# A two-layer streaming encoder on eight cores: where the first weights land, when the sample and the turned scores come, and a fourth input buffer

**Trace summary.** One profiled execution on the slowest core, in us unless ns is written; L12 is line 12 of the kernel. 1 busy time (PEld: TensorE's weight loads), 2 busy tenths in 40 slices (PEclk: granted clock), 3 DMA queues, 4 the chain that ended last, 5 costly groups with the idle time before them and its releaser, 6 DMA issues.

```text
span 3167.4 us, 57854 instructions; the slowest of 8 cores (3141.1 to 3167.4 us)
## 1 busy us (share of the span) xinstructions
PE 2875.1 (91%) x15590; PEld 1353.0 (43%) x15590; DVE 1875.3 (59%) x4137; ACT 1624.9 (51%) x3403; POOL 1458.3 (46%) x1649
## 2 busy tenths in 40 slices
PE   4678988889899999999999999999999999999997
PEld 2234434344444444444444444444444444444443
DVE  3358366387384765757574665747466575747562
ACT  1455364275364755545464654536375553636462
POOL 1246354275263644445363544536264443626362
PEclk9789999999999999999999999999999999999998
DMA  7379755597744534354554635444453634444353
GB/s 174 61 174 215 151 177 124 142 204 185 204 151 125 189 119 158 126 155 129 159 161 122 185 128 152 134 140 143 125 178 120 194 133 143 138 135 140 111 171 108
DMA packets 157022, 474.03 MB, mean 150 GB/s; under 512 B 17880, under 2 KB 20390, under 8 KB 156582
## 3 DMA queue, kind: packets, MB, share of 16 engines
q1 hardware_dynamic: 141990, 422.74, 41.9%
q0 software_dynamic: 14720, 47.59, 9.9%
HBM read 452.71 MB, written 65.12 MB: 163 GB/s over the span
## 4 chain that ended last, share of the span: by engine, by line
PE 65%; issue 9%; DVE 8%; ACT 7%; DMA 7%; POOL 3%; SPq 1%; DVEq 0%; ACTq 0%; POOLq 0%
PE psb L801 26%; PE psb L825 15%; PE psb L640 9%; PE psb L782 7%; ACT Pn L843 2%; DMA io<-x_p 2%; POOL sq L1419 1%; PE psb L677 1%; ACT L843 1%; DMA im_d<-wsF 1%; DMA wsM<-wm 1%; DVE cc L1377 1%; ACT cc L843 1%; POOL act L1419 1%; DMA wsF<-wu 1%
## 5 line engine op out<-in xcount | busy, mean ns | idle before, releaser
L801 PE MATMUL psb<-hnF,wsF 128*128 128x512 bf16 x5376 | 1221.4, 383 | 15.9 <-DVE fhalo L1383 6.8
L801 PEld LDWEIGHTS psb<-hnF,wsF 128*128 128x128 bf16 x5376 | 520.1, 98 | 652.5 <-issue 64.8
L843 ACT ACTIVATE cc<-psb,coltS 128x512 f32<-128x512 f32 x704 | 477.9, 689 | 563.5 <-PE psb L801 446.6
L825 PE MATMUL psb<-act,wsF 128*128 128x512 bf16 x2816 | 671.6, 390 | 15.5 <-DMA wsF<-wd 10.1
L1419 POOL TENSOR_TENSOR cc<-cc,ct 128x511 f32<-128x511 f32 x352 | 447.6, 1272 | 214.1 <-DVE fhalo L1383 134.1
L1419 POOL TENSOR_TENSOR act<-cc 128x512 bf16<-128x512 f32 x352 | 464.0, 1320 | 0.1
L825 PEld LDWEIGHTS psb<-act,wsF 128*128 128x128 bf16 x2816 | 274.3, 100 | 349.2 <-issue 54.7
L640 PE MATMUL psb<-hnM,wsM 128*128 128x512 bf16 x1624 | 383.7, 382 | 3.9 <-DVE hnM L1135 2.4
L1373 DVE SCALAR_TENSOR_TENSOR cc<-psb,coltS,cc 128x511 f32<-128x511 f32 x352 | 262.3, 745 | 210.6 <-ACT cc L843 210.5
L1377 DVE SCALAR_TENSOR_TENSOR cc<-psb,coltS,cc 128x510 f32<-128x510 f32 x352 | 261.2, 742 | 55.3 <-ACT ct L843 53.7
L1375 DVE SCALAR_TENSOR_TENSOR cc<-psb,coltS,cc 128x510 f32<-128x510 f32 x352 | 263.3, 748 | 37.7 <-DVE cc L1373 1.4
(11 more groups left out here) (222 smaller groups left out, 3153.8 us busy)
## 6 DMA issues: line engine op xcount, KB each, us to landing
wsF<-im_u SPq DMA_DIRECT2D x308, 512.0 KB, 4.1
wsM<-im_m SPq DMA_DIRECT2D x168, 512.0 KB, 4.1
wsF<-im_d SPq DMA_DIRECT2D x224, 352.0 KB, 3.0
wsF<-wu POOLq DMA_DIRECT2D x44, 512.0 KB, 8.8
im_u<-wsF SPq DMA_DIRECT2D x44, 512.0 KB, 8.3
y_p<-scr SPq DMA_DIRECT2D x64, 256.0 KB, 2.6
io<-x_p SPq DMA_DIRECT2D x56, 256.0 KB, 6.6
wsF<-wd POOLq DMA_DIRECT2D x32, 352.0 KB, 6.9
```

Of the source, the lines that this page charges most:

```text
L801: ins = e.matmul(b[:, p.sm * h * 256:p.sm * h * 256 + n], lhsT=wt[:, o:o + 128], rhs=p.hnF[:, k, 0:n], start=k == 0, stop=k == 7)
L825: ins = e.matmul(b[:, 0:n], lhsT=wt[:, k * 128:(k + 1) * 128], rhs=p.act[:, half * HK + k, 0:n], start=half == 0 and k == 0, stop=half == ...
L843: return self.e.activation(out=out, in_=in_, func=func, **kw)
```

**Starting point.**

- Median of 3 runs: 3159.98 us
- Profiled execution: 3168.97 us, span 3167.4 us on the slowest core (3141.1 to 3167.4)
- TensorE busy: 2875.1 us, 91%
- VectorE, ScalarE, GpSimd busy: 59%, 51%, 46%
- DMA engines' busy share, 50 to 100 us and 100 to 150 us: 0.47 and 0.35
- DMA share, 200 to 250, 250 to 300 and 650 to 700 us: 0.89, 0.92 and 0.98
- TensorE busy, first four stretches of 50 us: 17.56, 34.88, 33.26, 29.73 us
- TensorE granted clock, the same stretches: 1.00, 0.85, 0.77, 0.70
- One input piece, issue to landing: 6.6 us (median of 56)
- One up-weight tile cast, issue to landing: 8.8 us (median of 44)

**Task.**

```python
def trunk_layer(x, lp, pos0, past):
    h = rmsnorm(x, lp['g_mix'])
    z = h @ lp['w_in']                                   # 1024 -> 2048
    q, k, v, c_b, c_c, c_h, g_u, g_v, p_in = jnp.split(z, split_points(), axis=-1)
    q, k = partial_rope(q, pos), partial_rope(k, pos)
    # o_attn: sliding-window attention with sinks (prompt, or sample on cached rows)
    zc, conv_state = causal_dwconv(c_c * c_h, conv_past, lp['conv_w'])
    o_conv = c_b * zc
    # o_gmlp: u * (W_s LN(v) + b);  o_pool: trailing means 2/4/8/16 minus the token, per-group linear
    x = x + jnp.concatenate([o_attn, o_conv, o_gmlp, o_pool], axis=-1) @ lp['w_out']
    up = rmsnorm(x, lp['g_ffn']) @ lp['w_up']            # 1024 -> 5632
    up, ffn_state = causal_dwconv(up, ffn_past, lp['ffn_conv_w'])
    gate, val = jnp.split(up, 2, axis=-1)
    return x + (jax.nn.silu(gate) * val) @ lp['w_down'], states   # 2816 -> 1024
# twice (2 layers), then a final rmsnorm; for x_prompt (16, 2048, 1024) and x_sample (8, 32, 1024)
```

**Patch.** The last five mixer tiles of part 0 (k = 7 to 11) no longer pass through the ring of three: they are cast into the prompt's activation buffer `act`, which the first feed-forward network fills later, and GpSimd sends them together in slot j = 8, with the three small constants that it sent in its setup before. Where sample and prompt run in the same feed-forward stage, the sample's up block comes one slot behind the prompt's, and the fetch of the next up tile is issued behind both. The turn of the softmax scores (a transpose by matmul) comes a slot later, at the slot's head. The input ring has four buffers. ScalarE waits for the constants `colt` at its first norm and not in its setup. The first fetches of the feed-forward weights, the sample's second norm and some stores move to other slots.

```diff
 def slot_up(self, s, j, mp, fp, op):
         if fp:
-            self.f_load(s, j + 3)
-            for p in fp[::-1] if j else fp:
-                self.up(p, j)
+            if len(fp) > 1:
+                if j:
+                    self.up(fp[1], j - 1)
+                self.up(fp[0], j)
+                self.f_load(s, j + 3)
+            else:
+                self.f_load(s, j + 3)
+                self.up(fp[0], j)
...
+        if s == 0 and j == 8:
+            self.first_tiles()
...
         if j == 14:
-            self.m_load(s, 3 if s else 7)
+            self.m_load(s, 3)
...
 def slot_down(self, s, d, mp, fp):
         if mp and d == 14:
             self.norm_sum(mp[0], "F", 3)
-            self.norm_rs(mp[0], "F")
+            for k in range(4 * len(mp) - 4):
+                self.norm_sum(mp[1], "F", k)
+            for p in mp:
+                self.norm_rs(p, "F")
         if mp and d == 15:
-            self.norm_hn_all(mp[0], "F")
+            for p in mp:
+                self.norm_hn_all(p, "F")
+        if mp and 2 <= d < 6:
+            self.turn(mp[0], d - 2)
         if mp and 1 <= d < 5:
             self.scores(mp[0], d - 1)
...
         if fp:
+            if d == 0 and len(fp) > 1:
+                self.up(fp[1], NJ - 1)
...
-        if 1 <= d < 5:
-            self.turn(main, d - 1)
...
+        if s == 0 and d in (2, 4):
+            self.f_load(1, d // 2 - 1)
...
             if s == 0:
-                for t in range(3):
-                    self.f_load(1, t)
+                self.f_load(1, 2)
...
-        if d == 15 and both:
+        if d == 13 and both:
             for k in range(4):
                 self.norm_sq(mp[1], "F", k)
-                self.norm_sum(mp[1], "F", k)
-            self.norm_rs(mp[1], "F")
-            self.norm_hn_all(mp[1], "F")
...
 class ScalarE(Engine):
-    def setup(self):
-        self.e.wait_ge(*self.s.ld_const.at("colt"))
-
...
     def norm_rs(self, p, kind):
+        if p.i == 0 and p.x == 0 and kind == "M":
+            e.wait_ge(*s.ld_const.at("colt"))
...
 class GpSimd(Engine):
+    def first_tiles(self):
         for name in ("wmT", "bsr", "wpb"):
-            e.dma_start(out=m[name][:], in_=c.d[name]).then_inc(*s.ld_cast.inc(name))
+            self.e.dma_start(out=self.m[name][:], in_=self.c.d[name]).then_inc(*self.s.ld_cast.inc(name))
+        for k in range(7, NMT):
+            self.m_cast(0, k)
...
     def up_tail(self, p, j):
+        if p.i == 0 and p.x == 0 and j % 4 == 0 and j < 20:
+            e.wait_ge(*self.c.m_st(0, 7 + j // 4).at("m", 0, 7 + j // 4))
...
     def io_pieces(self, j):
-        return range(0, 3) if j == 0 else range(2 * j + 1, min(2 * j + 3, 8))
+        return range(0, 4) if j == 0 else range(2 * j + 2, min(2 * j + 4, 8))
...
     def m_tile(self, i, k):
+        if self.m_in_act(i, k):
+            return self.m["act"][0][:].rearrange("p j n -> p (j n)")[:, (k - 7) * 2048:(k - 6) * 2048]
...
-            "io": ring("io", 3, (128, 512)),
+            "io": ring("io", 4, (128, 512)),
```

More of the change, by code:

```diff
@@ L232 @@
     scores = softmax = turn = attend = back = history = out = up = up_tail = halo = down = piece
-    m_load = f_load = f_store = m_store = io_load = end = piece
+    first_tiles = m_load = f_load = f_store = m_store = io_load = end = piece
     def program(self):
@@ L326, in slot_up @@
         for p in mp:
-            if p.last and j == 18:
+            if p.last and j == (21 if p.sm else 18):
                 self.state_out("k", p)
-            if p.last and j == 20:
+            if p.last and j == 20 and not p.sm:
                 self.state_out("c", p)
@@ L335, in slot_up @@
         if j == 14:
-            self.m_load(s, 3 if s else 7)
+            self.m_load(s, 3)
         if j == 16:
-            self.m_load(s, 4 if s else 8)
+            self.m_load(s, 4)
         if j == 17:
-            self.m_load(s, 5 if s else 9)
+            self.m_load(s, 5)
         if j == (20 if both else 18):
             self.m_load(s, 6)
-        if j == 21 and s:
+        if j == 21:
             self.m_load(s, 7)
@@ L374, in slot_down @@
         if d == 0:
+            if both:
+                self.state_save("k", mp[1])
             for p in mp:
@@ L398, in slot_down @@
             self.value_ln(main, 1)
-            if s and not both:
+            if not both:
                 self.m_load(s, 8)
@@ L422, in slot_down @@
                 self.softmax(mp[1], 0)
-                if s:
-                    self.m_load(s, 8)
-                    self.m_load(s, 9)
+                self.m_load(s, 8)
+                self.m_load(s, 9)
+                self.pool_in(mp[1], 1)
         if d == 7:
@@ L432, in slot_down @@
                 self.pool_mean(mp[1], 0)
-                self.pool_in(mp[1], 1)
+                self.m_load(s, 10)
                 self.value_rs(mp[1])
@@ L440, in slot_down @@
                 self.pool_out(mp[1], 0)
-                self.m_load(s, 10)
             self.m_store(s, 8)
             if s == 0:
-                for t in range(3):
-                    self.f_load(1, t)
+                self.f_load(1, 2)
         if d == 9:
@@ L461, in slot_down @@
                     self.out(p, c + 1)
-            if d == 1 and p.last:
+            if d == 2 and p.sm:
+                self.state_out("c", p)
+            if d == (4 if p.sm else 1) and p.last:
                 self.state_save("c", p)
@@ L620, in norm_sum @@
         if k == 0:
-            self.bank("m" if kind == "M" else "nf", ("norm", kind) + p.id, s.dve_norm.at(kind, *p.id, 7))
+            self.bank("m" if kind == "M" or p.sm else "nf", ("norm", kind) + p.id, s.dve_norm.at(kind, *p.id, 7))
         b = self.m["ps"][self.c.bank[("norm", kind) + p.id]]
@@ L1453, in m_load @@
     def m_load(self, i, k):
-        if cast(i) and not (i == 0 and k < 7):
+        if cast(i) and i:
             self.m_cast(i, k)
@@ L1711, in __init__ @@
                      "Pn": Ring(m["Pn"]), "On": Ring(m["On"]), "ast": Ring(m["ast"]), "PT": Ring(m["PT"]), "fin": Ring(m["fin"])}
-        self.mring = [(0, k) for k in (0, 1, 2, 7, 8, 9, 10, 11)] + [(i, k) for i in range(1, NST) for k in range(NMT)]
+        self.mring = [(0, k) for k in (0, 1, 2)] + [(i, k) for i in range(1, NST) for k in range(NMT)]
         self.fring = [("m", 0, k) for k in range(3, 7)] + [("f", s, t) for s in range(1, NST + 1) for t in range(NFT)]
@@ L1751, in m_in_f, with m_in_act @@
         return i == 0 and 3 <= k < 7
+    def m_in_act(self, i, k):
+        return i == 0 and k >= 7
     def m_tile(self, i, k):
@@ L1762, in m_sig @@
             return s.fcast[k - 3]
+        if self.m_in_act(i, k):
+            return s.acast[k - 7]
         return (s.mcast if cast(i) else s.mload)[self.mat[i, k] % 3]
     def m_st(self, i, k):
-        return self.s.fstore[k - 3] if self.m_in_f(i, k) else self.s.mstore[self.mat[i, k] % 3]
+        if self.m_in_f(i, k):
+            return self.s.fstore[k - 3]
+        return self.s.astore[k - 7] if self.m_in_act(i, k) else self.s.mstore[self.mat[i, k] % 3]
     def m_landed(self, i, k):
@@ L1784, in m_free @@
     def m_free(self, i, k):
-        if self.m_in_f(i, k) or self.mat[i, k] < 3:
+        if i == 0:
             return []
@@ L1967, in emit @@
         s.fcast, s.fload, s.fstore = many("fcast", 4), many("fload", 4), many("fstore", 4)
-        s.ld_io, s.ld_tab, s.st_y, s.st_stg = many("ldio", 3), many("ldtab", 2), many("sty", 2), many("ststg", 2)
+        s.acast, s.astore = many("acast", 5), many("astore", 5)
+        s.ld_io, s.ld_tab, s.st_y, s.st_stg = many("ldio", 4), many("ldtab", 2), many("sty", 2), many("ststg", 2)
         s.st_gv = signal("stgv", 16)
```

**Forecast.** From about 820 us on TensorE, 91% busy, was taken to bound the kernel; in the first mixer waits lie on the path. The terms 40 + 18 + 7 + 12 = 77 us gave 3083 us, range 3045 to 3118 us.

**Outcome.** The edit saved 0.77% of the run time.

The changed kernel takes 0.9923 of the time before, with a 95% interval of [0.9899, 0.9947]: 0.9923 * 3159.64 = 3135.3 us, 24 us less. Several executions of these kernels were slowed by a lower clock on one die; they, or the cores of that die, are left out here and in all that follows. The forecast was 3083 us. The times of the experiments are worked out in the same way, as a ratio times 3159.64 us.

The account below looks back on a forecast made before the run.

Parts of the forecast that it names:

- The turn a slot later: From 820 us on, down-projection matmuls would cover the turns' 28.8 us wait for exponentials; with the input buffer, 40 us back.
- The fourth input buffer: From 820 us on, fetches starting a slot earlier would cut the input transposes' 27.4 us wait; with the turn, 40 us.
- The tiles sent ahead: First mixer: five tiles sent early into the idle activation buffer would cut the output projection's 22.7 us weight wait by 18 us.
- The constants: First mixer: ScalarE's first copy no longer stands behind the constants, 8.86 us on the chain; 7 us gained.
- The sample a block behind: Early stages: it hides the sample's 10.2 us halo-copy waits; 12 of 23 us counted, together with the turns' waits.
- the turns' early waits: Early stages: 12.7 us lost to the turns, counted with 10.2 us of halo copies; 12 of these 23 us expected back.
- the case for slower: Two cast stages: later fetch costs 3 us in each of 22 blocks (132 us), giving about 3215 us; slower: chance 0.05.
- busy DMA engines: Early stages: DMA engines 89% to 98% busy while weights are cast, a reason to count only 12 of 23 us.

**Why the prediction was wrong.**

Faster was right. Of the 77 us foretold, 24 came. Two steps failed. The main one is the fetch of the up-weights, issued behind GpSimd's two blocks in the two stages where the weights are cast: the sum put no cost on it, and it cost some 24 us. With the fetch alone moved ahead again, and all else as changed, the kernel takes 3108.5 us instead of 3135.3 us (ratios 0.9838 and 0.9923 to the kernel before). The other is a gain of about 20 us counted for a later turn, a move that moved nothing. The forecast gave 40 us for the turn and the input buffer together; shared out by the waits that it named, 28.8 and 27.4 us, that is about 20 us each.

- **The turn a slot later, counted at about 20 us: wrong, it gave next to nothing.** The forecast read a later slot number as a block of down-projection matmuls between the exponentials and the turn. It had to be read in the order of the engine's list. The turn stood at the end of one slot, and now stands at the head of the next; between the two places TensorE has nothing but, in two stages, one small transpose of a state row. Its list of instructions shows it in stage 1, before and after alike:

```
before                                   after
MATMUL psb<-hnM,wsM 128x512 x8           MATMUL psb<-hnM,wsM 128x512 x8
MATMUL psb<-ident_bf,Pn 128x128 x8       MATMUL psb<-ident_bf,Pn 128x128 x8     (the turn)
MATMUL psb<-kT,qab 128x192 x4            MATMUL psb<-kT,qab 128x192 x4          (the next scores)
MATMUL psb<-act,wsF 128x512 x11          MATMUL psb<-act,wsF 128x512 x11        (a down slot)
```

  The wait of the turns for ScalarE from 820 us on is 28.8 us in 32 waits before and after on the slowest cores, and 29.0 and 27.7 us as the mean of all cores. What a turn behind the down slot would give was not run.

- **The fourth input buffer, counted at about 20 us: right.** The transposes' wait fell from 27.4 to 5.7 us and the up slots of six stages that take in new pieces from 662.5 to 645.4 us. With three buffers put back the wait was 27.9 us and these slots took 17.9 us more.

- **The tiles sent ahead, counted at 18 us: right, in part by luck.** From the first to the last matmul of the first output projection it took 41.0 us before and 23.5 us after (from the cores' median start and end; 41.1 and 21.9 us as the median of each core's time). The forecast read the 22.7 us of waits for weights as the first mixer's. Of these only 14.4 us lie there; 8.4 us lie in the mixer of stage 2, where 9.0 us stand after the change. TensorE's waits before, 0 to 200 us:

```profile
PE psb L782 <- DMA wsM<-wm: 14.4, 2, 8.9
```

  The rest came from the clock, which the forecast did not count: without these waits TensorE is busy 19.40 us in the first output projection, at a granted clock of 0.99, in place of 23.80 us at 0.79 (the slowest core of each profile). This is read from the two traces; no run took this part out.

- **The constants, counted at 7 us: right in kind, too large.** The first projection starts 4.1 us earlier (42.6 to 38.5 us). The sample's first rows come behind the constants in SyncE's queue, and TensorE meets its wait for them, 11.2 us, before the norm. From the last matmul of the output projection to the first up matmul, 11.8 us became 6.4; these 5.4 us were not foreseen and are put down to the sample's second norm, which now runs beside the prompt's. Both are read from the traces alone.

- **The sample a block behind, counted at 12 us with the turns' early waits: wrong in sign.** The up slots of the two shared stages became 6.2 and 10.4 us longer. The forecast saw the later fetch, and put 132 us on it in the case for slower (3 us in each of 44 blocks); in the sum it only held the gain down to 12 of 23 us, and put no cost on it. The mechanism of the case for slower was right and its size off: moving the fetch ahead again gives 24 us back, 0.55 us for a block. The two stretches are then shorter than before the change (130.4 and 125.6 us against 135.8 and 127.7), mainly by 4.5 us less of TensorE's busy time and by 3.4 us less of waiting for input pieces in stage 1. The order of the sample is no cause of the loss: with the sample beside the prompt and the fetch still late the kernel took 3135.0 us. Nor did it hide the waits for the sample: TensorE waited 13.8 us for the sample's halo copies and 8.4 us for VectorE's other pieces of the sample (tile `ccs`) before the change, and 6.1 and 14.0 us after (mean of the cores, both stretches). The wait moved from one piece to another. The early turns' waits stood too, 12.7 us in 9 before and 12.0 us in 9 after. The forecast also took busy DMA engines for a cap. They were none in the changed kernel, where they were busy 0.83 of the stretch of stage 3, against 0.94 with the early fetch; whether they limit that one, no run shows.

The Trainium skill, DMA: Bandwidth & Descriptors, section Anatomy of one DMA, says that DMA engines do not wait on semaphores: any wait is done by the sequencer that issues, before dispatch. The trace agrees: in the changed kernel a fetch went out at 650.45 us behind GpSimd's sum at 648.01 us and its product at 649.24 us, though its buffer had been free since 644.39 us. Here the transfer stood in the list of the engine that issues it, and waited for what stood ahead.

The terms that the runs and traces bear out: -27 for the first mixer, -17 for the input buffer, 0 for the turn, +17 for the shared up slots, -27 in sum, against -28.6 us in the median span of the cores and -24 us in the timed runs, which go by the slowest core.

**What to carry to other kernels.**

A change of slot is a change of order only on the engine's own list: before a wait is counted as covered, write down which instructions come to lie between the producer and the reader. A prefetch that a computing engine issues stands behind that engine's waits: behind GpSimd's two blocks it went out 9.4 us after its buffer was free, ahead of them 3.5 us. Before a wait for a transfer is put down to busy DMA engines, look when the transfer was issued: here the kernel with the longer waits had the less busy DMA engines, 0.83 against 0.94.

**What the runs showed that was not expected.**

With the fetch late the transfers themselves were no slower: up-weights landed 7.6 us after issue (median of 19, stage 3), and 8.9 us with the fetch early, when the engines were fuller; the faster kernel had the slower transfers. Of the 11.5 us that the late fetch cost in stage 3, on the slowest core of each run, 4.5 us are TensorE's own busy time, 115.08 us against 110.55. The gaps lower the granted clock, 0.94 against 0.97, and the matmuls behind them pay again. From 640 to 646 us, with a gap of 4.27 us ahead of the first matmul, the granted clock was 0.72, so part of that stretch ran at the lower of its two levels of 1.2 and 2.4 GHz; in the 4 us that follow it was 1.00.
